# Modulation units moved into the norms' waits, and the first gate's four taken from the initial loads

**Profile.** One profiled execution on the slowest core, in us unless ns is written; L12 is line 12 of the kernel. 1 busy time (PEld: TensorE's weight loads), 2 busy tenths in 40 slices (PEclk: granted clock), 3 DMA queues, 4 the chain that ended last, 5 costly groups with the idle time before them and its releaser, 6 DMA issues.

```text
span 3079.0 us, 52738 instructions
## 1 busy us (share of the span) xinstructions
PE 2925.6 (95%) x21654; PEld 2539.3 (82%) x21654; DVE 1332.6 (43%) x2570; ACT 1134.6 (37%) x1729; POOL 1587.0 (52%) x1243
## 2 busy tenths in 40 slices
PE   6999999999999999999999988899999999899998
PEld 4787777878888777787778876799988899888998
DVE  3221337666554421234222346543556552456552
ACT  2211223333433221213212134533356664465663
POOL 1444443432223444444444544599855788656786
PEclk8999999999999999999999989999999999999999
DMA  7434332220000434434432231155543455343443
GB/s 304 176 116 178 138 117 78 83 73 2 3 2 29 164 124 164 171 119 150 156 120 99 84 114 55 56 171 180 196 151 112 152 181 182 140 151 124 150 171 129
DMA packets 58911, 389.89 MB, mean 127 GB/s; under 512 B 6480, under 2 KB 7760, under 8 KB 21360
## 3 DMA queue, kind: packets, MB, share of 16 engines
q1 hardware_dynamic: 49472, 322.07, 29.8%
q10 hardware_dynamic: 9072, 64.12, 5.9%
q0 software_dynamic: 192, 1.25, 0.1%
HBM read 386.36 MB, written 1.05 MB: 126 GB/s over the span
## 4 chain that ended last, share of the span: by engine, by line
PE 68%; POOL 16%; issue 8%; DVE 4%; ACT 3%; DMA 1%; POOLq 0%; ACTq 0%; DVEq 0%
PE bank L654 18%; PE bank L655 18%; PE bank L656 18%; POOL ring_lo L2676 15%; PE bank L688 2%; PE bank L1251 1%; PE bank L979 1%; PE bank L944 1%; ACT w_hi L1420 1%; PE bank L991 1%; DVE core L2579 0%; PE bank L952 0%; DVE core L2523 0%; POOL core L2749 0%; PE bank L1271 0%
## 5 line engine op out<-in xcount | busy, mean ns | idle before, releaser
L2676 POOL TENSOR_TENSOR ring_lo<-ring,w_hi 128x512 fp32r<-128x512 f32 (+1 forms) x832 | 1092.3, 1343 | 1049.0 <-ACT w_hi L1420 1048.8
L656 PE MATMUL bank<-h_hi,ring_lo 128*128 128x256 f32 (+1 forms) x3256 | 1079.8, 332 | 0.0
L654 PE MATMUL bank<-h_hi,w_hi 128*128 128x512 f32 (+1 forms) x2384 | 842.4, 353 | 32.7 <-POOL ring_lo L2676 16.1
L655 PE MATMUL bank<-h_lo,w_hi 128*128 128x512 f32 (+1 forms) x2448 | 848.9, 347 | 0.0
L656 PEld LDWEIGHTS bank<-h_hi,ring_lo 128*128 128x128 f32 x3256 | 625.7, 192 | 58.1 <-issue 0.5
L1420 ACT ACTIVATE w_hi<-ring 128x2048 fp32r<-128x2048 f32 (+2 forms) x226 | 395.0, 1749 | 466.2 <-PE bank L656 379.6
L654 PEld LDWEIGHTS bank<-h_hi,w_hi 128*128 128x128 f32 x2384 | 457.0, 192 | 110.4 <-issue 33.6
L655 PEld LDWEIGHTS bank<-h_lo,w_hi 128*128 128x128 f32 x2448 | 469.8, 192 | 53.3
L656 PE MATMUL bank<-hid_r,ring_lo 128*128 128x256 f32 (+1 forms) x1088 | 364.7, 335 | 0.0
L2072 DVE SCALAR_TENSOR_TENSOR core<-core,bank 128x512 f32<-128x512 f32 (+1 forms) x88 | 54.7, 622 | 603.8 <-ACT core L1486 603.8
L654 PE MATMUL bank<-hid_r,w_hi 128*128 128x512 f32 (+1 forms) x808 | 288.8, 357 | 2.3 <-POOL ring_lo L2676 2.3
(11 more groups left out here) (421 smaller groups left out, 4332.0 us busy)
## 6 DMA issues: line engine op xcount, KB each, us to landing
ring<-w SPq DMA_DIRECT2D x88, 1024.0 KB, 4.8
zbuf<-ada_later ACTq DMA_DIRECT2D x60, 1024.0 KB, 4.9
ring<-up SPq DMA_DIRECT2D x48, 1024.0 KB, 4.8
ring<-w SPq DMA_DIRECT2D x64, 704.0 KB, 4.1
ring<-down SPq DMA_DIRECT2D x32, 768.0 KB, 4.3
ring<-dn_in SPq DMA_DIRECT2D x16, 1024.0 KB, 4.8
ring<-mla_in SPq DMA_DIRECT2D x16, 1024.0 KB, 4.9
ring<-ada SPq DMA_DIRECT2D x12, 1024.0 KB, 8.4
```

The lines of the kernel that those rows point to most:

```text
L654: pe.matmul(out, a[0], b[0], start=start, stop=False)
L655: pe.matmul(out, a[0], b[1], start=False, stop=False)
L656: return pe.matmul(out, a[1], b[0], start=False, stop=stop)
L2676: ins = pool.tensor_tensor(like(ring_lo[:, r, a:b], part), like(ring[:, r, a:b], part), part.bitcast(F32), ALU.subtract)
```

**Old kernel.**

| What | Value |
|---|---|
| time, median of 3 runs | 3090.69 us (3080.12 to 3091.68) |
| the profiled execution: its time, its span | 3080.78 us, 3079.0 us |
| mean granted TensorE clock of that execution | 0.974 |
| PE busy | 2925.6 us, 95% of the span |
| POOL, DVE, ACT busy | 1587.0, 1332.6, 1134.6 us |
| units of norms 1 to 5 (`zbuf<-ada_later` loads) | 60, 1024 KB each, 4.9 us to landing (median) |
| units of norm 0 (`ring<-ada` loads) | 12, 1024 KB each, 8.4 us to landing (median) |
| PE waits for a modulation (L654 <- DVE amp L1976) | 3.3 us in 2 waits |

**Reference program.**

```python
def _modulated_norm(h, gain, shift, scale):
    return _rms_norm(h, gain) * (1.0 + scale) + shift
...
# per layer i, three sublayers: ffn, mixer, ffn; mx and mc hold shift, scale and gate of each
# (nine 1024-wide pieces of silu(cond) @ ada_w[i] + ada_b[i], one set for x, one for ctx)
x = x + FFN_RESIDUAL * mx[:, 0, 2] * _swiglu(_modulated_norm(x, norm_g[i, 0], mx[:, 0, 0], mx[:, 0, 1]), ffn_w1[i, 0], ffn_w2[i, 0])
hx = _modulated_norm(x, norm_g[i, 1], mx[:, 1, 0], mx[:, 1, 1])
...
x = x + mx[:, 1, 2] * ox
x = x + FFN_RESIDUAL * mx[:, 2, 2] * _swiglu(_modulated_norm(x, norm_g[i, 2], mx[:, 2, 0], mx[:, 2, 1]), ffn_w1[i, 1], ffn_w2[i, 1])
```

**Patch.** The first ring stream has 8 units (shift and scale of norm 0) in place of 12. Norm 0's gate units and the shift and scale units of norm 1 are the 12 units that stand in the first half FFN. The gates of norms 1 to 5 stand four each in the last slots of later up-projections. The shift and scale units of norms 2 to 5, eight each, are loaded ahead into memory that is free at the time (`UNIT_HOME`) and run around the square sums and the spread of norms 1 to 4: three ahead of the sums, two ahead of the spread, and two, three, two and none behind it. The few that are left stand in the projection behind the norm. ScalarE makes the high half of the first up-projection slot in the middle of norm 0's chunks instead of after them.

```diff
-STREAMS = [("ada", 12, 2048)]
+STREAMS = [("ada", 8, 2048)]
...
-MOD_IN = {(0, 0): 0, (0, 1): 1, (2, 0): 2, (2, 1): 3, (3, 0): 4}
+MOD_IN = {(0, 0): 0}
+SCALES_IN = {1: 2, 2: 3, 3: 4, 4: 5}
+GATES_IN = {(0, 1): 1, (1, 0): 2, (1, 1): 3, (2, 0): 4, (2, 1): 5}
...
+BEFORE_SUMS, BEFORE_SPREAD = 3, 5
+AFTER_SPREAD = {1: 7, 2: 8, 3: 7, 4: 5}
...
+            def unit(at, g, bank):
+                n = at + g
+                pe.wait_ge(unit_landed[LANDS_WITH[at][g]], LANDED_BEFORE[LANDS_WITH[at][g]] + 16 * unit_loads(at, g))
+                partials(psum[bank][:, 0:256], homes[UNIT_HOME[n]], g % 4, g % 4 == 0, g % 4 == 3).then_inc(unit_mm, 1)
...
+            def norm_sums(k, t0):
+                if k not in SCALES_IN:
+                    square_sums(k, t0)
+                    spread(k, t0)
+                    return
+                pe.wait_ge(x_done, CREDIT + X_BEFORE[k] - (2 if k == 2 else 1))
+                for g in range(BEFORE_SUMS):
+                    scale_unit(k, g)
+                square_sums(k, t0)
+                for g in range(BEFORE_SUMS, BEFORE_SPREAD):
+                    scale_unit(k, g)
+                spread(k, t0)
+                for g in range(BEFORE_SPREAD, AFTER_SPREAD[k]):
+                    scale_unit(k, g)
...
 def up(...)                                    # PE, up-projection
+                            if kg is not None:
+                                if n in (8, 9) and at_n in (4, 8):
+                                    unit(GATE_AT[kg], 2 * (n - 8) + at_n // 8, STAT)
+                                if n == 10 and at_n == 12:
+                                    gate_sums(kg)
...
 def norm(k, t0)                                # ScalarE
+                    if k == 0 and c == 3:
+                        high("w1_000", 0, 0, 0)
...
 def ffn(f, k, t0, after)                       # ScalarE
+                    if hf == 1 and k + 1 in AFTER_SPREAD and k != 1:
+                        for g in range(5 if k == 3 else 7):
+                            load_unit(SCALE_AT[SCALES_IN[k + 1]], g)
...
 def delta                                      # ScalarE, end of the mixer of norm 1
                 act.wait_ge(hn_done, 8)
+                for g in range(6):
+                    load_unit(SCALE_AT[3], g)
                 act.activation(head_r, head_r, ACT.Sqrt).then_inc(hstd_done, 1)
...
+                for g in range(6, 8):
+                    load_unit(SCALE_AT[3], g)
                 high("dn_out", 1, 0, 1)
...
-                        for p in range(HEAD_UNITS // 2, UNITS // 2):
-                            pair_take(p)
                         for g in range(2):
                             load_ada(0, g, g)
-                        first_highs("w1_000")
+                        high("w1_000", 1, 0, 1)
...
-                    if k == 0:
-                        for n in range(HEAD_UNITS, UNITS):
-                            ada_head(n)
-                        pe.wait_ge(mod_done, 1)
-                        for p in range(HEAD_UNITS // 2, UNITS // 2):
-                            ada_pair_sum(p)
```

More of the change, by code:

```diff
@@ L104 @@
 GROUPS = 4
-MOD_IN = {(0, 0): 0, (0, 1): 1, (2, 0): 2, (2, 1): 3, (3, 0): 4}
 HEAD_UNITS = 8
+MOD_IN = {(0, 0): 0}
+SCALES_IN = {1: 2, 2: 3, 3: 4, 4: 5}
+GATES_IN = {(0, 1): 1, (1, 0): 2, (1, 1): 3, (2, 0): 4, (2, 1): 5}
+GATE_AT = {1: 0, 2: 20, 3: 24, 4: 36, 5: 40}
+SCALE_AT = {2: 4, 3: 12, 4: 28, 5: 44}
+UNIT_HOMES = {at: ["Z0", "Z1", "C", "Z0"] for at in GATE_AT.values()}
+UNIT_HOMES[SCALE_AT[2]] = UNIT_HOMES[SCALE_AT[4]] = ["C", "H0", "H1", "H2", "H3", "Z0", "Z1", "C"]
+UNIT_HOMES[SCALE_AT[3]] = ["B0", "B1", "B2", "B3", "B4", "B5", "Z0", "Z1"]
+UNIT_HOMES[SCALE_AT[5]] = ["C", "H0", "H1", "H2", "H3", "B3", "B4", "B5"]
+UNIT_HOME = [home for at in sorted(UNIT_HOMES) for home in UNIT_HOMES[at]]
+UNIT_TILE = {at + g: UNITS * k + g for k, at in GATE_AT.items() for g in range(4)}
+UNIT_TILE.update({at + g: UNITS * k - HEAD_UNITS + g for k, at in SCALE_AT.items() for g in range(8)})
+LANDS_WITH = {at: [0, 0, 1, 1, 2, 2, 2, 3][:len(UNIT_HOMES[at])] for at in UNIT_HOMES}
+LANDS_WITH[SCALE_AT[5]] = [0, 0, 1, 1, 2, 3, 3, 3]
+BEFORE_SUMS, BEFORE_SPREAD = 3, 5
+AFTER_SPREAD = {1: 7, 2: 8, 3: 7, 4: 5}
 PARAMS = [("ada_b", 288), ("norm_g", 96), ("dn_conv", 120), ("dn_a", 64), ("dn_dt", 64), ("dn_gain", 1),
@@ L286, in build @@
         ada_w = zbuf[:, 0:2 * SLOT].rearrange("p (b f) -> p b f", b=2)
+        hflat = h[:, :, :].rearrange("p c t -> p (c t)")
+        homes = {"Z0": zbuf[:, 0:SLOT], "Z1": zbuf[:, SLOT:2 * SLOT], "C": core[:, 4352:4352 + SLOT],
+                 "H0": hflat[:, 0:SLOT], "H1": hflat[:, SLOT:2 * SLOT],
+                 "H2": core[:, 7168:7168 + SLOT], "H3": core[:, 7168 + SLOT:7168 + 2 * SLOT]}
+        homes.update({f"B{n}": big[:, n * SLOT:(n + 1) * SLOT] for n in range(6)})
+        scale_ev = [core[:, 6400:6656], core[:, 6656:6912]]
+        gate_ev = core[:, 6912:7168]
         tanh2 = core[:, 1024:2048].rearrange("p (b t) -> p b t", b=2)
@@ L443, in build @@
         head_summed = sem("head_summed")
+        unit_landed = [*ada_landed, params_in, x_in]
+        LANDED_BEFORE = [16 * UNITS // 2, 16 * UNITS // 2, 16, 16]
+        unit_mm, scale_out, scale_summed = ada_mm, pair_out, head_summed
         gate0_done = sem("gate0_done")
@@ L605, in like, with unit_loads @@
             return v if len(part.shape) == 2 else v.rearrange("p (c f) -> p c f", f=256)
+        def unit_loads(at, g):
+            return sum(LANDS_WITH[a].count(LANDS_WITH[at][g]) for a in LANDS_WITH if a <= at)
         def used(name, n):
@@ L694, in ada_head @@
                 w = weights(pe, "ada", n // RING, n % RING)
-                bank = n // 2 if n < HEAD_UNITS else 4 + (n - HEAD_UNITS) // 2
-                partials(psum[bank][:, (n % 2) * 256:(n % 2) * 256 + 256], w).then_inc(slots_used, 1)
+                partials(psum[n // 2][:, (n % 2) * 256:(n % 2) * 256 + 256], w).then_inc(slots_used, 1)
             def ada_pair_sum(p):
@@ L718, in ada_sum, with scale_unit, scale_sums, gate_sums @@
                 mm.then_inc(ada_summed, 1)
+            def unit(at, g, bank):
+                n = at + g
+                pe.wait_ge(unit_landed[LANDS_WITH[at][g]], LANDED_BEFORE[LANDS_WITH[at][g]] + 16 * unit_loads(at, g))
+                partials(psum[bank][:, 0:256], homes[UNIT_HOME[n]], g % 4, g % 4 == 0, g % 4 == 3).then_inc(unit_mm, 1)
+            def scale_unit(k, g):
+                unit(SCALE_AT[SCALES_IN[k]], g, OUT_BANK + g // 4)
+            def scale_sums(k):
+                for b in range(2):
+                    pe.wait_ge(scale_out, HEAD_UNITS // 2 + 2 * (k - 1) + b + 1)
+                for b in range(2):
+                    at = psum[OUT_BANK + 1][:, 256 + 16 * b:272 + 16 * b].rearrange("p (v f) -> p v f", f=4)
+                    for q in range(2):
+                        mm = pe.matmul(at[:, :, 2 * q:2 * q + 2], scale_ev[b][:, q * 128:(q + 1) * 128], sel[:, 0:8], start=True, stop=True)
+                mm.then_inc(scale_summed, 1)
+            def gate_sums(kg):
+                pe.wait_ge(ada_out, GROUPS + kg)
+                at = psum[MISC][:, 32:48].rearrange("p (v f) -> p v f", f=4)
+                for q in range(2):
+                    mm = pe.matmul(at[:, :, 2 * q:2 * q + 2], gate_ev[:, q * 128:(q + 1) * 128], sel[:, 0:8], start=True, stop=True)
+                mm.then_inc(ada_summed, 1)
+            def norm_sums(k, t0):
[12 more added lines that the diff above has]
+                    scale_unit(k, g)
             def ffn(f, k, t0):
@@ L723, in ffn @@
                     name = f"w1_{l}{half}{hf}"
+                    kg = GATES_IN.get((f, hf))
                     def up(n, i, u, name=name, hf=hf):
@@ L739, in up @@
                                 ada_part(m, i * 2 + u // 2, u % 2, u, u == 0, u == 3)
+                            if not isinstance(n, int):
+                                continue
+                            if hf == 0 and k in SCALES_IN:
+                                if n == 8 and at_n == 1 and AFTER_SPREAD[k] == 7:
+                                    scale_unit(k, 7)
+                                if n == 10 and at_n == 10:
+                                    scale_sums(k)
+                            if kg is not None:
[3 more added lines that the diff above has]
+                                    gate_sums(kg)
                         mm.then_inc(slots_used, 1)
@@ L745, in ffn, with project_out @@
                         pe.wait_ge(mod_done, m + 1)
-                        if m == 0:
-                            pe.wait_ge(gate0_done, 1)
                     over_slots(pe, 11, up)
                     project_out(f"w2_{l}{half}{hf}", X_BEFORE[k] + DC * hf, (hid_hi, hid_lo), 11, 0, t0, m=m,
-                                ready=(hid_done, CREDIT + FHC * f + 11 * hf))
-            def project_out(name, base, src, kc, parts, t0, s0=None, m=None, ready=None):
```

(102 more changed lines are left out.)

**Outcome.** Run time went down by 1.3%.

The changed kernel takes 3045.96 us (median of 4 runs, 3042.46 to 3055.98), the kernel before in the same rounds 3091.18 us (3080.12 to 3092.38). The ratio is 0.9867, with a 95% interval of 0.9834 to 0.99: 31 to 51 us less. The forecast was 3062 us, 3045 to 3077: the time lies at the lower edge of the range; the direction was right, and the gain that was forecast (28 us) was too small (45 measured). The profiled execution took 3048.31 us, with a span of 3046.5 us.

A forecast was written before the change was run, and what follows sets the result against it. TensorE, busy for 95% of the span, was taken as the limit where the change acts. Terms: 25 + 3.5 + 3.3 + 7 - 11 - 2.7 = 25 us off, 28 with the clock, giving 3062 us, range 3045 to 3077.

The forecast's parts named there:

- Units, sums and modulation waits out of the projections: Up- and down-projections: 23 units fewer save 25 us, seven fewer small sums 3.5, ended waits for finished modulations 3.3.
- The price of 1.1 us: Inside a projection, one modulation unit costs TensorE 1.0 us plus about 0.1 for the next matmul's start-up.
- Longer norms: Four norms: units ahead of square sums and spread start each chain later, costing 2 to 3.5 us each, 11 in all.
- a better clock: In the norms' filled waits the clock falls less, giving a little back: 25 us off becomes 28.
- The sum: Whole kernel: the prediction's terms added, 25 + 3.5 + 3.3 + 7 - 11 - 2.7 = 25 us off.
- Head: Kernel start: first weight split after the fourth chunk, near 45.2 us instead of 52.4; first projection about 7 us earlier.
- Load issues in the delta mixer: Delta mixer's last chain: eight load issues on ScalarE's queue at some 0.35 us each cost 2.7 us.
- The other side: Four norms: late load bursts or a held-up weight ring make TensorE wait some 10 us each, about 3105 us; slower: 0.05.

**Why the gain was larger than forecast.**

The main cause of the gain is that 23 modulation units left the projections, where each costs 1.25 us of TensorE's time, for waits of the norms in which they cost almost nothing. Leaving the units out of the old kernel's projections shortened two stretches by 30.1 us for 24 units and 15.3 for 12. Leaving the 27 units out of the waits of the new kernel (23 from the projections, four that the initial loads pushed on) gained nothing: the first projection matmuls behind the four norms came 5.8 us earlier in all, and the first 48 behind each norm took 6.1 us more in all, at the lower clock.

Point by point, for the way to norm 5 (28 us forecast, 43.3 in the traces):

- **Units, sums and modulation waits out of the projections: 25 + 3.5 + 3.3 = 32 us forecast, about 37 measured.** The mechanism was right. The price of 1.1 us counted the unit (1.0) and 0.1 for the next matmul's start-up; measured, it is 1.25, so the 25 us are 29. The first FFN is 13.2 us shorter; the second and third, counted from the 49th projection matmul behind their norms, 22.8 and 2.6; two units that stood among the first 48 matmuls make some 2.5 more. The mixers, into which four units and their sums moved, are 3.7 longer beside the load issues below, 1.9 of it the new wait for ScalarE's copy.
- **Longer norms: the term that was mis-sized most.** The prediction put 2 to 3.5 us on each of four norms, 11 in all, and only 3 us back from a better clock: 8 us of loss. Measured from the last projection matmul to the first behind the norm, the four norms are 6.5 us longer together (38.7 to 45.2): 0.1 in norm 1, 2.0 to 2.4 in the others. Up to the 49th matmul behind each they are 1.7 us shorter (94.7 to 93.0). Of the 8.3 us between, some 2.5 are those two units, one behind norm 2 and one behind norm 3, and 5.8 are the clock's. So the norms cost 0.8 us and not 8, which is half of the 15 us that were missed. (The prediction also had 23 units in the waits; 27 stand there.) Those two units in TensorE's timeline before:

```profile
1032.74 1.07 PE L688 MATMUL bank<-zbuf,cond 128*32 128x256 f32 x16
...
1438.77 1.07 PE L688 MATMUL bank<-zbuf,cond 128*32 128x256 f32 x16
```

  - The sum took each unit's time off the wait in front of it, as if TensorE's own chain ended every wait. In norm 1 ScalarE's did: behind the last projection it first splits the next weights and loads a table, and only then takes the root. ScalarE's timeline before:

```profile
456.71 3.71 ACT L1420 ACTIVATE w_hi<-ring 128x2048 fp32r<-128x2048 f32 x2 [7.57 <-PE bank L656]
460.44 1.28 ACT L1465 ACT_TABLE_LOAD   x1
461.74 0.26 ACT L1465 ACTIVATE tok<-bank,con 128x4 f32<-128x4 f32 x1
```

ScalarE's timeline after:

```profile
434.23 3.71 ACT L1511 ACTIVATE w_hi<-ring 128x2048 fp32r<-128x2048 f32 x2 [7.06 <-PE bank L687]
437.96 1.28 ACT L1575 ACT_TABLE_LOAD   x1
...
439.25 0.26 ACT L1575 ACTIVATE tok<-bank,con 128x4 f32<-128x4 f32 x1
```

  - The root comes 5.3 us after the norm's begin (456.45) before and 5.2 after (434.06), though three units now stand ahead of the sums: they ran behind ScalarE's 3.71 and 1.28 us. The row of TensorE's wait for VectorE's reciprocal names only the last step of the chain, and was read as if the square sums alone stood behind it. (That table load is what the Trainium skill, "ScalarE: Activation LUTs", What ACT_TABLE_LOAD costs, gives as about 1283 ns; the trace agrees with 1.28 us.)
  - In norms 3 and 4 ScalarE was behind the square sums by only 0.6 and 0.1 us, and the units do delay the chain there: the root comes 1.2 us later and the spread 2.4. In norm 2 TensorE's units alone set the spread: the two ahead of it took 3.21 us in place of 1.93, at a granted clock of 0.58, and the spread began 2.6 us behind the end of VectorE's reciprocal (996.78 us). TensorE's timeline after:

```profile
996.20 3.21 PE L719 MATMUL bank<-big,cond 128*32 128x256 f32 x32
999.34 1.01 PE L712 MATMUL bank<-con,tok 128*128 128x128 f32 x4
```

  - The clock gives the delays back. Before, TensorE idled through most of a norm, and its first matmuls behind norm 3 then took 0.63 us (the lower of its two levels, 1.2 GHz); with the waits filled they take 0.40 (2.4 GHz). In 38 us around norm 1 the granted clock is 0.82 before, 1.00 after, and 0.82 again with the units left out of the waits. The Trainium skill, "TensorE: Matmul & The Clock Gate", Loop structure matters more than you think, has the same for a long DMA wait between matmuls, after which TensorE goes cold; here the waits were on other engines, and the rows agree.
- **Head: 7 us forecast, 9.2 in the trace.** Right, with a surplus that isn't the change's. With the split put back late the first projection began at 58.64 us, against 59.34 before and 50.1 or 52.6 with the early split; the early split is worth 6.0 to 6.4 us.
- **Load issues in the delta mixer: 2.7 us forecast, 2.6 measured, in part by luck.** TensorE waits 2.7 us for the root of the heads before and 5.3 after. The sum took eight issues at 0.35 us; only six stand ahead of the root, and they took 3.08 us together, 0.51 each (ScalarE's timeline after):

```profile
934.66 3.08 ACTq L1549 DMA_DIRECT2D big<-ada_later  x6
```

- **The other side** (late bursts of loads, 10 us of wait in each norm) didn't happen: no unit in a norm waited for its load, with landings of 6.3 to 11.0 us (medians of the groups) for loads issued one after another.

**What to carry to other kernels.**

Work that a bound engine does inside its full stretches can be nearly free in a wait, and what it delays may be less than the wait's row says: before pricing it, follow the chain that ends the wait through the other engines and see what they do between. Count the clock too: filling an idle stretch of TensorE also speeds up the matmuls behind it, so the end of the norm is not its first matmul but the point at which the pace is the old one.

**What was not expected of the hardware.**

One copy on VectorE that takes 0.30 us elsewhere took 12.35 in the profiled execution of the changed kernel, in the last FFN of the first block:

```profile
2053.98 12.35 DVE L2228 CAST hid_r<-core 128x256 f32 x1 [0.17 <-DVE core L2224]
```

TensorE waited 8.8 us for it and ran slower for a while after (granted clock 0.83 from 2067 to 2081 us). The stretch with this copy is 11.2 us longer than before, and 10.9 are left at the end. The same copy took 12.33 us in the old kernel with the units left out of the projections, and 12.35 in the changed kernel with the first split put back late; no copy of its kind took over 1.45 us in the kernel before and in the changed kernel without the units in the waits. The change doesn't bring it, since a variant of the old kernel has it as well; what does, these runs don't show. It moves the total by more than any single norm here, so stages were compared, not totals. Three of the four times of the kernel before lie 10.6 to 12.3 us above the fourth; they have no trace, so it isn't shown whether the copy was late in them. The 45 us between the medians rest on that; the 43.3 us up to norm 5 don't.

The clock also moved the head: with the same eight loads, norm 0's spread stood at 34.7 us in one execution and at 36.9 and 37.2 in two others. From 28 to 32 us the granted clock was 0.84 in the one and 0.50 in the two, and the 16 matmuls of the square sums took 1.95 us in place of 3.57 and 3.58.
